# Half of the late modulation sums moved from the projections into the attention and solve stage

## What was changed

Sums 8 to 15, their loads and their products go into the solve.

In the list of steps the sums 8 to 15 leave the steps `q` and `k`. Each is cut into two halves of 128 x 1024, and one half follows every second of the first 32 steps of the solve. Their four `ada` steps leave the steps `v` and follow the four steps `W` of the solve. The eight tiles go through two buffers of their own, which lie where r, k, v and a of the RWKV heads lay, so the first load comes after the last transposition (`trBK`). A load waits until the sum before it is done. Loads 8 to 11 are issued behind the first part of `w_out` and wait for no step of the solve but those of their sums; loads 12 to 15 are issued behind a second part of `w_out`, which waits for the step `NP(1, 1)`. The second load of x goes behind all of them. Two semaphores are merged into others to make room for two new ones.

```diff
     for n in range(4):
-        steps += ([("q", n)] if n else []) + acc(8 + n)
+        steps += [("q", n)] if n else []
 ...
-    for n in range(4):
-        steps += [("k", n)] + acc(12 + n)
+    steps += [("k", n) for n in range(4)]
 ...
-    for t in range(TT):
-        steps += [("v", t), ("ada", ADA_FIRST + 4 + t)]
+    steps += [("v", t) for t in range(TT)]
 ...
+    ada_at = solve.index(("W", 0))
     for n, s in enumerate(solve):
         steps.append(s)
+        if n % 2 and n < 32:
+            steps.append(("acc", 8 + n // 4, n // 2 % 2))
+        if ada_at <= n < ada_at + 4:
+            steps.append(("ada", ADA_FIRST + 4 + n - ada_at))
 ...
         late = [Wt[:, 12288:14336], Wt[:, 14336:16384], Rc(19456, 21504)]
+        late2 = [Rc(7168, 9216), Rc(9216, 11264)]
+
+        def late_buf(i):
+            return late[i % 3] if i < KT else late2[i % 2]
 ...
             def late_load(i):
                 if i == 0:
                     sp.wait_ge(ada1_mm, 1)
-                if i >= 3:
+                if 3 <= i < KT:
                     sp.wait_ge(ada_acc, i - 1)
-                if i == 10:
-                    job_done(sp, ("ada", ADA_FIRST + 3))
+                if i >= KT + 2:
+                    sp.wait_ge(ada_acc, i)
                 n = 2 * D * (1 + i // KT)
-                sp.dma_start(late[i % 3], ada_v[:, i % KT, n:n + 2 * D]).then_inc(late_in[i % 3], 16)
+                sp.dma_start(late_buf(i), ada_v[:, i % KT, n:n + 2 * D]).then_inc(
+                    late_in[i % 3] if i < KT else late2_in[i % 2], 16)
 ...
-                elif n in (2, 3, 4):
-                    for i in ((5, 6, 7, 8), (9, 10, 11, 12), (13, 14, 15))[n - 2]:
+                elif n == 2:
+                    for i in (5, 6, 7):
                         late_load(i)
 ...
             w_out_part(5, KT, wout_in)
-            sp.dma_start(x_sb, a["x"][0].rearrange("(t p) d -> p t d", p=P)).then_inc(x_in, 16)
-
+            for i in range(KT, KT + 4):
+                late_load(i)
             job_done(sp, ("NP", 1, 1))
             w_out_part(2, 4, wout_in)
+            for i in range(KT + 4, 2 * KT):
+                late_load(i)
             job_done(sp, ("W", TT - 1))
             w_out_part(4, 5, wout_in)
+            job_done(sp, ("ada", ADA_BLOCKS - 1))
+            sp.dma_start(x_sb, a["x"][0].rearrange("(t p) d -> p t d", p=P)).then_inc(x_in, 16)
 ...
                 if kind == "acc":
-                    i = step[1]
-                    dve.wait_ge(late_in[i % 3], 16 * (i // 3 + 1))
-                    w, c = late[i % 3], cs[:, i % KT:i % KT + 1]
+                    i, half = step[1:]
+                    w, c = late_buf(i), cs[:, i % KT:i % KT + 1]
+                    prev = late_buf(i - 1)
+                    if i < KT:
+                        dve.wait_ge(late_in[i % 3], 16 * (i // 3 + 1))
+                    else:
+                        dve.wait_ge(late2_in[i % 2], 16 * ((i - KT) // 2 + 1))
+                        hs = slice(D * half, D * half + D)
+                        w, prev = w[:, hs], prev[:, hs]
                     if i % KT:
-                        ins = v.scalar_tensor_tensor(out=w, in0=w, scalar=c, in1=late[(i - 1) % 3], op0=ALU.mult, op1=ALU.add)
+                        ins = v.scalar_tensor_tensor(out=w, in0=w, scalar=c, in1=prev, op0=ALU.mult, op1=ALU.add)
                     else:
                         ins = v.tensor_scalar(w, w, c, None, ALU.mult)
-                    ins.then_inc(ada_acc, 1)
-                    dve.wait_ge(ada_acc, i + 1)
+                    if half == 0:
+                        link(ins)
+                    else:
+                        ins.then_inc(ada_acc, 1)
+                        dve.wait_ge(ada_acc, i + 1)
                     continue
```

More of the change, by code:

```diff
@@ L80, in acc @@
     def acc(i):
-        return [("acc", i)]
+        return [("acc", i, None)]
     def turned(first):
@@ L339, in build @@
         late_in = [sem(f"late_in{s}") for s in range(3)]
+        late2_in = [sem(f"late2_in{s}") for s in range(2)]
         ada_acc = sem("ada_acc")
@@ L390, in build @@
         mean_mm = sem("mean_mm")
-        y_cen = sem("y_cen")
         y_sq = sem("y_sq")
@@ L421, in build @@
         sel_rdy = sem("sel_rdy")
-        sat_rdy = sem("sat_rdy")
         bias_one = sem("bias_one")
@@ L479, in build @@
         late = [Wt[:, 12288:14336], Wt[:, 14336:16384], Rc(19456, 21504)]
+        late2 = [Rc(7168, 9216), Rc(9216, 11264)]
+        def late_buf(i):
+            return late[i % 3] if i < KT else late2[i % 2]
         def ada_sum(b):
-            i = 7 if b < ADA_FIRST + 4 else 15
             c = 512 * ((b - ADA_FIRST) % 4)
-            return late[i % 3][:, c:c + 512]
+            return late_buf(KT - 1 if b < ADA_FIRST + 4 else 2 * KT - 1)[:, c:c + 512]
         def by_par(m, par):
@@ L819, in _ @@
             for ct in range(CT):
-                act.wait_ge(y_cen, ct + 1)
+                act.wait_ge(y_sum, CT + ct + 1)
                 s.activation(lnS[:, ct, :], lnC[:, ct, :], ACT.Square).then_inc(y_sq, 1)
@@ L1091, in _ @@
                 v.scalar_tensor_tensor(out=lnC[:, ct, :], in0=ps[:, 6 + ct, :], scalar=-1.0 / HD, in1=lnY[:, ct, :],
-                                       op0=ALU.mult, op1=ALU.add).then_inc(y_cen, 1)
+                                       op0=ALU.mult, op1=ALU.add).then_inc(y_sum, 1)
             for ct in range(CT):
@@ L1628, in _ @@
             s_.activation(gm, gm, ACT.Exp).then_inc(gexp_rdy, 1)
-            s_.activation(sat[:], sat[:], ACT.Sigmoid, scale=ALPHA).then_inc(sat_rdy, 1)
+            s_.activation(sat[:], sat[:], ACT.Sigmoid, scale=ALPHA).then_inc(gexp_rdy, 1)
             xt_evac(0, 0)
@@ L1858, in _ @@
             bias_down(0)
-            dve.wait_ge(sat_rdy, 1)
+            dve.wait_ge(gexp_rdy, 3)
             def step(n, where, before, terms=(), done=0):
```

## The program it belongs to

```python
cond = jax.nn.silu(c)
mod = (cond @ ada_w[l] + ada_b[l])[:, None, :]           # (1, 6 * 1024)
sh1, sc1, g1, sh2, sc2, g2 = jnp.split(mod, 6, axis=-1)
h = rms_norm(x, norm1[l]) * (1.0 + sc1) + sh1
zp = h @ w_in[l]                                          # projections
y_rwkv = rwkv7_mixer(zp[..., :RWKV_IN], ...)
y_pool = pool_mixer(zp[..., RWKV_IN:RWKV_IN + POOL_DIM], ...)
y_fox = fox_mixer(zp[..., RWKV_IN + POOL_DIM:], ...)      # causal attention
mixed = jnp.concatenate([y_rwkv, y_pool, y_fox], axis=-1)
x = x + g1 * (mixed @ w_out[l])
h = rms_norm(x, norm2[l]) * (1.0 + sc2) + sh2
x = x + g2 * moe_ffn(h, ...)                              # 32 experts, top 4
return rms_norm(x, norm_f)
```

## The kernel as it stood

| what | value |
|---|---|
| time, median of 3 runs | 1630.07 us (1626.98 to 1631.4) |
| profiled execution: time, span | 1626.56 us, 1624.6 us |
| TensorE busy | 1542.7 us (95%) |
| VectorE busy | 1341.9 us (83%) |
| ScalarE busy | 979.2 us (60%) |
| GpSimd busy | 187.9 us (12%) |
| granted TensorE clock, mean | 0.977 |
| DMA | 506.81 MB, 312 GB/s over the span |

### One profiled run, no edit

The page is one execution under the profiler, slowest core; times in us unless marked ns, Lnnn a source line. Parts: engine busy times, 40 slices in busy tenths (PEclk is TensorE's granted clock), DMA queues, the critical chain, the costliest instruction groups (busy, mean ns, idle before and its releaser), DMA issues.

```text
span 1624.6 us, 22048 instructions
## 1 busy us (share of the span) xinstructions
PE 1542.7 (95%) x8260; PEld 1163.2 (72%) x8260; DVE 1341.9 (83%) x1048; ACT 979.2 (60%) x787; POOL 187.9 (12%) x210
## 2 busy tenths in 40 slices
PE   3999989998699999999999999999999999999996
PEld 2444358845567787888888888888888888888873
DVE  5557447474878999999999999999999999999987
ACT  4013233311546776777777777777777777777772
POOL 1000121000001110100000100000110000010051
PEclk9999999998789999999999999999999999999998
DMA  9686020242369998999999999999999999999993
GB/s 377 254 343 236 29 91 29 69 168 110 143 258 347 339 390 335 381 388 390 388 380 383 381 380 387 396 391 376 387 379 387 386 395 385 377 388 377 375 379 123
DMA packets 85761, 506.81 MB, mean 312 GB/s; under 512 B 11008, under 2 KB 12336, under 8 KB 33360
## 3 DMA queue, kind: packets, MB, share of 16 engines
q1 hardware_dynamic: 70880, 453.85, 71.5%
q0 software_dynamic: 9104, 34.08, 5.8%
q10 hardware_dynamic: 5728, 18.18, 2.8%
HBM read 477.25 MB, written 28.84 MB: 312 GB/s over the span
## 4 chain that ended last, share of the span: by engine, by line
PE 87%; DVE 7%; DMA 2%; issue 2%; ACT 1%; POOL 1%; SPq 0%; DVEq 0%; POOLq 0%
PE ps L2067 61%; PE ps L1218 8%; PE ps L2083 2%; PE ps L1991 2%; PE ps L1295 2%; PE ps L1120 2%; PE ps L1224 2%; DVE w_lo L1474 2%; PE ps L2046 2%; DMA Wt<-in_ada_w 2%; PE ps L2056 1%; PE ps L1166 1%; PE ps L1193 1%; PE ps L1185 1%; PE ps L2089 0%
## 5 line engine op out<-in xcount | busy, mean ns | idle before, releaser
L1474 DVE TENSOR_TENSOR w_lo<-w_raw,w_hi 128x2048 fp32r<-128x2048 f32 x384 | 864.9, 2287 | 72.5 <-ACT w_hi L1468 72.4
L1468 ACT ACTIVATE w_hi<-w_raw 128x2048 fp32r<-128x2048 f32 x384 | 736.6, 1920 | 291.0 <-PE ps L2067 291.0
L2067 PE MATMUL ps<-w_hi,xTh 128*128 128x512 f32 x1024 | 408.3, 399 | 6.4 <-DVE w_lo L1474 5.8
L2067 PE MATMUL ps<-w_lo,xTh 128*128 128x512 f32 x1024 | 401.6, 392 | 0.0
L2067 PE MATMUL ps<-w_hi,xTl 128*128 128x512 f32 x1024 | 275.7, 391 | 0.0
L2067 PEld LDWEIGHTS ps<-w_hi,xTh 128*128 128x128 f32 x1024 | 194.6, 190 | 60.0 <-issue 16.5
L2067 PEld LDWEIGHTS ps<-w_hi,xTl 128*128 128x128 f32 x1024 | 193.4, 189 | 40.4
L2067 PEld LDWEIGHTS ps<-w_lo,xTh 128*128 128x128 f32 x1024 | 194.3, 190 | 38.5
L2067 PE MATMUL ps<-w_hi,aTh 128*128 128x512 f32 x512 | 202.4, 395 | 0.0
L2067 PE MATMUL ps<-w_lo,aTh 128*128 128x512 f32 x512 | 199.4, 389 | 0.0
L2067 PE MATMUL ps<-w_hi,aTl 128*128 128x512 f32 x512 | 157.6, 389 | 0.0
(11 more groups left out here) (396 smaller groups left out, 1372.3 us busy)
## 6 DMA issues: line engine op xcount, KB each, us to landing
w_raw<-in_moe_w_gu SPq DMA_DIRECT2D x256, 1024.0 KB, 6.6
w_raw<-in_moe_w_down SPq DMA_DIRECT2D x128, 1024.0 KB, 7.0
Wt<-in_ada_w SPq DMA_DIRECT2D x19, 1024.0 KB, 10.4
y_rows<-R ACTq DMA_DIRECT2D x30, 512.0 KB, 6.7
Wt<-in_w_in SPq DMA_DIRECT2D x5, 2048.0 KB, 13.4
y_rows<-Wt POOLq DMA_DIRECT2D x1, 8704.0 KB, 40.7
R<-in_ada_w SPq DMA_DIRECT2D x5, 1024.0 KB, 8.2
R<-in_x SPq DMA_DIRECT2D x2, 2048.0 KB, 10.3
```

Of the source, the lines that this page charges most:

```text
L1468: nc.scalar.activation(w_hi[:, at[-1] % HI_SLOTS, :], w_raw[:, at[-1] % RAW_SLOTS, :], ACT.Copy).then_inc(hi_rdy, 1)
L1474: nc.vector.tensor_tensor(w_lo[:, s, :], w_raw[:, s, :], w_hi[:, at[-1] % HI_SLOTS, :].bitcast(F32), ALU.subtract).then_inc(lo_rdy, 1)
L2067: ins = mm(ps[:, bank0 + c, :], x[:, k, :], w[:, 512 * (banks * i + c):512 * (banks * i + c) + 512], start=(first and i == 0 and x is xh a ...
```

## On the chip

Change in run time: +2.7%.

The change makes the kernel slower: 1670.65 us (1668.66 to 1682.28, 4 runs) against 1629.6 us of the kernel before in the same runs, a ratio of 1.0269 with a 95% interval of 1.0246 to 1.0293, or 41 us. The forecast was 1654 us, 1638 to 1668. The profiled execution took 1669.95 us with a span of 1668.0 us.

What follows compares the result with a forecast made beforehand. It took TensorE to bound the projections, and VectorE's in-order list to hold up the solve; 5, 8, 6.5 and 8.5 us made 28, less 4 gave 24, thus 1654 us, range 1638 to 1668.

Steps and rivals of the forecast that it cites:

- the sum of 24 us: Attention and solve: load waits and products on the path add 28 us, less 4 for TensorE's queued work.
- The waits for loads: Solve: VectorE, in order, waits 5 us for load 8, 8 for load 12, 6.5 together for five others.
- The projections gain nothing from losing loads and products: Projections: TensorE is busy 40.00 of 40 us, so taking loads and products away shortens nothing on the path.
- The four late matmuls cancel: Projections and solve: four matmuls over partitions leave the projections' path and return in the solve, for no net change.
- Load 8 behind a part of w_out: 5 us; load 12 behind another: 8 us: Solve: load 8, behind 1.5 MB, lands about 231.7, wanted 226.7; load 12, behind 1 MB, at 268, wanted before 259.70.
- The five other loads: 1.3 us each, 6.5 together: Solve: loads 10, 11, 13, 14, 15 start after the previous sum, wanted some 3.5 us later, but take 4.8.
- Half of the products are on the path: 8.5 us: Solve: products take some 17.5 us on VectorE, by 2.35 each; half put on the path, 8.5 us.
- Take off 4 us for what TensorE has queued ahead: Attention and solve: matmuls TensorE has queued ahead cover 4 us of the 28 us added.

Runs made afterwards that it cites:

- the waits for the loads alone: Kernel before, plus waits for spare 1 MB loads and one-column settings where the change puts half products: 1656.49 us against 1627.3, ratio 1.0164.
- the products alone: Kernel before, plus the 16 half products done once more in the solve on data already in buffers, without loads: 1649.31 us, ratio 1.0131.
- the four late matmuls alone: Kernel before, plus four spare late matmuls behind the solve's steps W, second load of x behind them: 1635.4 us, ratio 1.0042.

## Afterwards

### Why the prediction was wrong in size

The main cause of the loss is that VectorE, which works through one list in order for the triangular solve and attention, now also waits there for loads that cannot be issued ahead, and does the products in the same list. With the waits for the loads alone the stage of attention and solve grew by 25.5 us, with the products alone by 16.5; with the four late matmuls alone the part in which they lie grew by 5.2. The sum is 47.2, and the whole change lengthened the stage by 43.3, so the three cover each other for 4 us. The stage starts 2.1 us earlier for want of the late matmuls in the projections. That makes 41.1 us; the medians differ by 41 (1670.65 against 1629.6 us), the profiled spans by 43.4, of which 2.3 us in the experts stay unexplained. That the loads would be covered and the products be the main cost is refuted: the waits alone, with next to no added work, made the kernel 29 us slower.

Direction, place and the two main costs were foreseen; the sum of 24 us was too small by 17. Three terms failed. The waits for loads were put at 19.5 us together and cost 25.5, of which 9.6 are slower matmuls, for which the forecast had no term. The products were put at 8.5 and cost 16.5. The late matmuls were put at nothing and cost 3.0 net. They were short by 6, 8 and 3 us. Step by step:

- **The projections gain nothing from losing loads and products.** Right: TensorE stayed busy for 40.00 of 40 us there.
- **The four late matmuls cancel.** Not quite: the stage starts 2.1 us earlier without them in the projections, and they cost 5.2 in the solve (27.1 in place of 21.9 us for the part in which they lie), where TensorE had no gap for them.
- **Load 8 behind a part of w_out: 5 us; load 12 behind another: 8 us.** Right: 5.6 and 9.0 us of waiting. With the part of w_out ahead of load 12 moved behind all the loads, VectorE waited for load 12 only 1.3 us, and the kernel took 5.3 us less. No run moved the part ahead of load 8.
- **The five other loads: 1.3 us each, 6.5 together.** Too small: 4.9, 3.6, 0, 3.3 and 0.4 us, 12.2 together. The forecast took two average steps of the solve, 3.5 us, as the distance from the end of a sum to the next. The distance has to be read in VectorE's own list: before load 10 it had nothing there between the sum and the next product, so it waited for the whole 4.9 us of the load.
- **Half of the products are on the path: 8.5 us.** Wrong, and the largest miss: 16.5 us with the products alone. The half had no measurement behind it, and eight products at the 2.35 us that one took in the kernel before are 18.8 us, not 17.5. VectorE was busy for only 25.90 of 40 us before, but of its 40.2 idle us in the stage 32.9 were waits for results of TensorE, in a chain in which the engines answer each other. A product put into the list delays VectorE's next result, and with it the chain: 21.1 us of products made 12.1 us of idle TensorE and 4.4 us of slower matmuls.
- **Take off 4 us for what TensorE has queued ahead.** The size is about right, perhaps by luck: the parts overlap by 4.0 us, or by 2.5 if the late matmuls are taken at the 3.7 us by which the whole stage grew with them alone. That queued work of TensorE is what covers them no run shows.
- **TensorE's clock was left out.** This is the missing term. From 282 to 292 us, around the end of the wait for load 12, TensorE was busy for 1.04 of 10 us, and the granted clock of this stretch was 0.58 on the mean, between its levels of 1.2 and 2.4 GHz; in the next 10 us, of which TensorE was busy for 9.28, it was 0.74. Over the stage TensorE needed 104.3 us in place of 92.7. 5.0 of this lie in the part with the late matmuls; the other 6.6 us are the same matmuls as before in the first part, at a granted clock of 0.85 in place of 0.96. With the waits alone the slower matmuls made 9.6 us, with the products alone 4.4, so this cost of the parts does not add up to that of the whole. The Trainium skill, in "TensorE: Matmul & The Clock Gate", section "HAM oscillation — how this bites in real kernels", describes a kernel with waits for DMAs between its bursts of matmuls, in which the clock drops at each wait and the next burst starts slowly; the trace agrees, with VectorE between the DMA and TensorE (six transpositions of 128 x 128 took 1.54 us behind an idle 8.23 us, and 0.88 us in the kernel before).

So the waits were estimated by their length, and their price is their length plus the slower matmuls behind them, less what is covered: with the waits alone 24.0 us of VectorE's waiting made 16.0 us of idle TensorE and 9.6 us of slower matmuls.

### What to carry to other kernels

Idle time of an engine inside a chain that alternates between engines is not room for other work: read whether it idles because nothing is there to do, or because it waits for the answer to its own last result, and count most of the added work there (16.5 of 21.1 us here). A load that is released by the product before it and wanted by the next costs its time from issue to landing, less what the waiting engine has in its own list between the two (here 4.9 us with nothing between, and no wait where other steps filled the time); average steps say little about it. When a wait leaves TensorE idle, add the slower matmuls behind it to the price.

### What the hardware showed that was not expected

- The lower clock above: 6.6 us of the 43 in the stage, for the same matmuls as before. It is not new with the change: in the kernel before, the granted clock from 240 to 250 us was 0.70, behind a wait of 2.34 us for GpSimd.
- VectorE and GpSimd held each other up. Attention's scaling of 128 x 384 took 0.75 us for a pair of instructions in the kernel before, and 2.48 us with the products alone, where it ran beside two steps of GpSimd, of which the first had started 0.34 us earlier. The Trainium skill, in "SBUF — State Buffer", section "Who interferes with whom", says that the two share a pair of ports which one instruction holds to its end while the other is blocked; these rows agree. It happens in the kernel before too: a later pair of the same size took 1.76 us there beside an instruction of GpSimd. In the stage GpSimd's own busy time for the same 14 instructions was 18.24 us before, 21.11 after the change, 23.32 with the products alone and 17.73 with the waits alone. How much of the 16.5 us of the products is due to this no run separates.
